# A two-layer mixer and mixture-of-experts block: the third scan quarter moved ahead, and two gate chunks of layer 2 multiplied in plain fp32

## What was changed

In both layers the third quarter's scan (`scan(2)`) stands ahead of the normalisation and gating of `ho` and of the copy `turned(3)` on VectorE. In layer 2, gate chunks 0 and 1 leave the list of divided weights: ScalarE's two high parts and GpSimd's two low parts go, and TensorE's `gate(0)` and `gate(1)` take the raw fp32 form.

```diff
         def divided(l):
...
-            early = tuple((("gate", l, c), "lq" if c == 4 else "pT") for c in (0, 1, 3, 4, 5)) if l > 0 else ()
+            early = tuple((("gate", l, c), "lq" if c == 4 else "pT") for c in (3, 4, 5)) if l > 0 else ()
...
-                    for c in (0, 1, 3, 4, 5):
+                    for c in (3, 4, 5):
                         low_by_pool("gate", l, c)
...
                 evac(hv, ("hv", l), by(256))
-                if l > 0:
-                    high_part("gate", l, 0)
                 act.activation(hgs, by(256)(full(act, "hg", l)), ACT.Sigmoid).then_inc(S("hg_sig"), 1)
...
                 gate(0)
-                if l > 0:
-                    high_part("gate", l, 1)
                 for i in range(2):
...
                 turned(1)
+                scan(2)
                 dve.wait_ge(S("ho_rms"), L)
                 ho8 = ho.rearrange("p b (h k) -> p (b h) k", k=HG_K)
                 ins = dve.tensor_tensor(ho8, full(dve, "ho", l)[:, :].rearrange("p (g k) -> p g k", k=HG_K),
...
                 dve.tensor_tensor(ho, ho, hgs, ALU.mult).then_inc(S("ho_ready"), 1)
                 turned(3)
-                scan(2)
                 turned(5)
                 scan(3)
```

## The program it belongs to

```python
for l in range(DEPTH):
    proj = h @ w_in[l]
    u, hq, hf, hi, hg, cq, ckv, kidx, widx, gates = jnp.split(proj, split_at, axis=-1)
    y_ssm = s5_branch(u, ...)
    y_hg = hgrn2_branch(hq, hf, hi, hg, ...)
    y_att = dsa_branch(cq, ckv, kidx, widx, ...)
    g = jax.nn.sigmoid(gates.astype(jnp.float32)).reshape(bsz, seq, N_BRANCHES, D_MODEL)
    mixed = g[:, :, 0] * y_ssm + g[:, :, 1] * y_hg + g[:, :, 2] * y_att
    mix_out = mixed.astype(h.dtype) @ w_o[l]
    h = layer_norm(DEEPNORM_ALPHA * h + mix_out, ln_g[l, 0], ln_b[l, 0])
    ...
# in s5_branch: 16 groups of 64 complex states, a linear recurrence over the tokens
_, _, h_re, h_im = lax.associative_scan(_ssm_combine, (ar, ai, bu_re, bu_im), axis=1)
# in hgrn2_branch: normalised output times silu of a gate
o = rms_norm(o, norm_g).reshape(bsz, seq, HGRN_WIDTH) * jax.nn.silu(g_out.astype(f32))
```

## Where the time went without the edit

| what | value |
|---|---|
| median of 3 runs | 1679.96 us (1674.95 to 1680.15) |
| the profiled execution, its own time | 1676.65 us |
| its span in the trace | 1674.8 us |
| TensorE busy | 1640.2 us (98%) |
| VectorE / ScalarE / GpSimd busy | 1355.4 / 986.5 / 305.9 us |
| VectorE's four scans in layer 1, start to end of each | 6.7, 10.1, 8.0, 10.0 us |
| GpSimd's work on a quarter beside them | none beside the first; the whole of quarter 0 beside the second scan; the end of quarter 1 beside the third; quarter 2 beside the fourth |

### Profiler output for the unedited kernel

One profiled execution on the slowest core, in us unless ns is written; L12 is line 12 of the kernel. 1 busy time (PEld: TensorE's weight loads), 2 busy tenths in 40 slices (PEclk: granted clock), 3 DMA queues, 4 the chain that ended last, 5 costly groups with the idle time before them and its releaser, 6 DMA issues.

```text
span 1674.8 us, 22649 instructions
## 1 busy us (share of the span) xinstructions
PE 1640.2 (98%) x8865; PEld 1395.6 (83%) x8865; DVE 1355.4 (81%) x1228; ACT 986.5 (59%) x863; POOL 305.9 (18%) x390
## 2 busy tenths in 40 slices
PE   8999999999999999999999999999999999999997
PEld 8887879999898878788888888888888888888885
DVE  4778884454577988788999888898888998989997
ACT  4215424534332543577777777777777777777774
POOL 7827310790423641000000000000000000000000
PEclk9999999999999999899999999999999999999999
DMA  9442366555444235699999899999999999999992
GB/s 285 136 134 64 126 220 208 193 184 177 130 130 150 79 118 185 233 379 371 351 368 386 319 365 376 363 365 372 335 370 370 358 364 336 365 376 363 369 375 109
DMA packets 224885, 454.63 MB, mean 271 GB/s; under 512 B 7338, under 2 KB 69852, under 8 KB 224780
## 3 DMA queue, kind: packets, MB, share of 16 engines
q1 hardware_dynamic: 223168, 448.33, 75.4%
q0 software_dynamic: 1504, 4.82, 1.0%
q10 hardware_dynamic: 108, 0.03, 0.0%
HBM read 452.09 MB, written 1.05 MB: 271 GB/s over the span
## 4 chain that ended last, share of the span: by engine, by line
PE 89%; DVE 6%; POOL 2%; ACT 1%; issue 1%; POOLq 0%; DVEq 0%
PE bank L1085 85%; PE bank L1568 1%; PE bank L1324 1%; PE bank L1170 1%; ACT prob L922 0%; DVE h_att L1800 0%; POOL sp L759 0%; PE bank L1652 0%; POOL him L764 0%; POOL hre L758 0%; PE bank L1334 0%; DVE xi L1864 0%; DVE lk L1784 0%; DVE lq L1783 0%; DVE xr L1861 0%
## 5 line engine op out<-in xcount | busy, mean ns | idle before, releaser
L1712 DVE TENSOR_TENSOR split<-raw,split 128x2048 fp32r<-128x2048 f32 x336 | 767.7, 2293 | 88.9 <-ACT split L824 84.4
L824 ACT ACTIVATE split<-raw 128x2048 fp32r<-128x2048 f32 x336 | 646.5, 1924 | 189.2 <-PE bank L1085 189.2
L1085 PE MATMUL bank<-split,xe_h 128*128 128x512 f32 x1792 | 575.0, 393 | 1.1 <-DVE xe_l L2054 1.1
L1085 PEld LDWEIGHTS bank<-split,xe_h 128*128 128x128 f32 x1792 | 336.4, 188 | 72.3 <-DVE split L1712 2.0
L1085 PE MATMUL bank<-split,xe_l 128*128 128x512 f32 x896 | 349.0, 390 | 0.0
L1085 PE MATMUL bank<-split,et_h 128*128 128x512 f32 x896 | 286.3, 390 | 0.0
L676 POOL TENSOR_SCALAR stat<-stat 128x1 f32<-128x1 f32 (+1 forms) x10 | 2.6, 261 | 1158.0 <-DVE stat L2149 982.6
L1085 PEld LDWEIGHTS bank<-split,et_h 128*128 128x128 f32 x896 | 168.2, 188 | 34.7
L1085 PEld LDWEIGHTS bank<-split,xe_l 128*128 128x128 f32 x896 | 168.4, 188 | 33.4
L1085 PE MATMUL bank<-split,et_l 128*128 128x512 f32 x448 | 174.4, 389 | 0.0
L1704 DVE TENSOR_TENSOR split<-raw,split 128x2048 fp32r<-128x2048 f32 x33 | 79.1, 2401 | 81.3 <-ACT split L816 81.3
(11 more groups left out here) (424 smaller groups left out, 2387.7 us busy)
## 6 DMA issues: line engine op xcount, KB each, us to landing
raw<-in_moe_w_gate_dram SPq DMA_DIRECT2D x112, 1024.0 KB, 7.1
raw<-in_moe_w_up_dram SPq DMA_DIRECT2D x112, 1024.0 KB, 7.3
raw<-in_moe_w_down_dram SPq DMA_DIRECT2D x112, 1024.0 KB, 6.7
raw<-in_w_in_dram SPq DMA_DIRECT2D x36, 1024.0 KB, 5.2
raw<-in_ffn_w_gate_dram SPq DMA_DIRECT2D x11, 1024.0 KB, 5.4
raw<-in_ffn_w_up_dram SPq DMA_DIRECT2D x11, 1024.0 KB, 5.5
raw<-in_ffn_w_down_dram SPq DMA_DIRECT2D x11, 1024.0 KB, 5.3
raw<-in_w_o_dram SPq DMA_DIRECT2D x8, 1024.0 KB, 5.2
```

Of the source, the lines that this page charges most:

```text
L824: act.activation(whi[(N_SPLIT + j) % SPLIT], raw[s], ACT.Copy).then_inc(S("hi_full"), 1)
L1085: ins = pe.matmul(dst, lhs, rhs, start=start, stop=stop)
L1712: dve.tensor_tensor(wlo[m], raw[s], whi[m].bitcast(F32), ALU.subtract).then_inc(S("lo_full"), 1)
```

## Timing with the edit

The kernel needs nearly the same time, 0.26% more.

| | before | changed |
|---|---|---|
| median | 1678.34 us (20 runs, 1671.82 to 1682.05) | 1681.59 us (20 runs, 1679.41 to 1685.73) |
| ratio to before | | 1.0026, 95% interval 1.0018 to 1.0035 |
| profiled execution, its own time | 1676.65 us | 1682.59 us |

What follows compares the result with a forecast made beforehand. The prediction took TensorE to bound the kernel where the change acts. Gates at +1.3 us and the scan at +1.2 us summed to +2.5 us (0.15%) on 1679.96 us, giving 1682 us, range 1676 to 1688 us.

Steps and rivals of the forecast that it cites:

- the scan's term: VectorE's third scan, both layers: filling idle time starts the next scan up to 2.5 us earlier, yet +0.6 us per layer, +1.2.
- The chain to gate chunk 8: TensorE, each layer: turned(3) behind the scan starts chunk 8 3.4 to 5.4 us late; 3.35 us spare leaves 0 to 2.
- The length of the scan: VectorE's moved third scan, running beside GpSimd's second quarter, takes 8 to 10 us, as the table's scans did.
- The gate chunks: Layer 2, chunks 0 and 1 raw: four halves add 2.2 us on TensorE, waits of 0.44 and 0.46 go; net +1.3 us.

## Afterwards

### Why the prediction was right on the whole, and wrong in the scan's term

Forecast was 1682 us, in 1676 to 1688, and most likely within 0.3% of before; measured were 1681.6 us and +0.26% (0.18 to 0.35). The time fits better than the reasoning: the forecast rise was 2.5 us (0.15%), below the measured interval, on a median of before of 1679.96 us that 20 runs put at 1678.34. That the sum still came so near is luck: the median of before was 1.6 us too high, and the two parts, forecast at 1.2 us (scan) and 1.3 us (gates), cost 3.0 and 4.2 us alone but only 4.4 us together.

**The main cause.** The third scan, moved ahead, puts 11.4 us of VectorE's work in front of the `ho` product and of the copy `turned(3)`, which free the two PSUM banks that TensorE writes next. TensorE waits 7.5 us for the product in layer 2, in place of 3.3 us for GpSimd's last states; in layer 1, with the scan's move alone, it waits 7.3 us. With the scan behind the `ho` products and that copy on ScalarE, the raw gate chunks kept, the kernel took 1677.9 us in place of 1681.6; with the gate chunks divided as before it took 1674.5 us in this order, under the 1677.3 us of before. With the scan's move alone it took 1681.1 us.

**The chain to gate chunk 8 (the step that failed).** The forecast named one bank, that of `turned(3)`, with chunk 8 3.4 to 5.4 us late and +0.6 us a layer. It missed the other: the first state product shares a bank with `ho`, and this product, 1.9 us or more, and four transposes stand between that bank and chunk 8. Measured from the first exponentiation, chunk 8 was 7.4 us late in layer 1 and 9.4 us in layer 2. Of the 9.4, 3.35 came back as the wait for GpSimd that was gone, and 1.7 because the last state product ran in 1.9 us and not 3.6; left are about 4.3 us, as the stretch from the first exponentiation to the last `mixed_l` subtraction shows (100.5 against 96.2 us). When one of the banks was made free, the other still held: the move alone with that copy on ScalarE took 1680.8 us, with only the `ho` products ahead of the scan 1680.4 us. This last kernel and that of 1674.5 us differ only in the copy, which VectorE does behind the scan in the one and ScalarE in the other, and their third scans take 9.4 us each: these 6 us are that bank's.

**The length of the scan.** 8 to 10 us were forecast, as the scans before; it took 11.4 us in both layers, against 8.0 us for the same scan before, so 3.4 us of the delay are the longer scan. All four recurrences now run beside GpSimd's second quarter: a pair takes 3.2 to 3.3 us, against 1.3 us for each of this quarter's pairs before. The Trainium skill, "SBUF — State Buffer", section "SBUF: two separate sides", says that VectorE and GpSimd share a pair of ports as an exclusive lock, held for a whole instruction, also where VectorE's has two SBUF inputs and GpSimd's reads SBUF; the trace agrees in that both slow each other: GpSimd's product with the cosines beside these recurrences takes 1.64 us, against 1.26 us before.

**The gate chunks.** +1.3 us was forecast: 2.2 us for four raw halves less 0.9 us of waits. The stretch from the first level to the first exponentiation of layer 2 shows just that: 72.5, 72.6 and 72.5 us in the three traces with raw chunks, 71.2 to 71.3 us in the five with divided. The runs don't agree with it, nor with each other: raw chunks alone took 1682.1 us against 1677.3 (ratio 1.0025, 1.0012 to 1.0038); with the scan behind the `ho` products and the copy on ScalarE they added 3.5 us (1677.9 against 1674.5), and with the scan moved ahead only 0.5 us (1681.6 against 1681.1). The mean granted clock of the runs was lower with the raw chunks, 0.9869 (12 runs) against 0.9894 (35 runs) of before, and 0.9864 against 0.9890 where they added 3.5 us. That they draw more falls of the clock fits this, but wasn't isolated and stays open.

**Why the parts do not add up.** Alone they cost 3.0 (0.8 to 5.4) and 4.2 us (2.0 to 6.4), together 4.4 (3.0 to 5.9), so that they overlap at all isn't clear of the noise; the traces give a reason why they may. TensorE's clock fell to half for 10 to 14 us in one layer, both or neither, also where the layer's code was that of before. With the third scan where it was, this cost 3.7 us (99.9 us for layer 1's stretch with the raw chunks alone, 96.2 before). Where TensorE would wait for VectorE's `ho` product anyway, it costs nothing: with the scan moved alone, the stretch took 100.1 us without such a fall and 98.5 us with one. So by these traces a layer without a fall loses 4 us by the move, and one with a fall gains about 1 us (98.5 and 98.6 against 99.9 us). The runs fit this: before, those with a mean clock of 0.992 took 1675.9 us on average (7 runs), of 0.990 and 0.991 1675.6 us (9), of 0.988 1679.4 us (11), of 0.985 1681.8 us (3); the changed kernel took 1682.0 us at 0.988 (11) and 1681.6 us at 0.990 to 0.991 (6). That the move hides falls is read from single traces and these groups; it was not switched on and off.

### What to carry to other kernels

Before filling an engine's idle time with work from further down, list everything behind it in program order that another engine waits for, by its PSUM bank as well as by its data; here 2.5 us of VectorE's idle time was filled at the price of 7.5 us of TensorE's. The filler belongs behind such a release, or the release goes to an engine that is free: here one bank was mended in each way, and both together turned a loss of 3 us into a gain of 3, while either alone gained under 1 us. And one trace is one execution: a cost read from it holds for the state its clock was in, so look at the granted clock of the stretch before comparing two.

### What the runs showed of the hardware

TensorE's granted clock fell to half (1.2 in place of 2.4 GHz) while the engine was busy without a gap: 13.00 of 13.00 us at clock 0.50 in layer 1 of the changed kernel, 11.00 of 11.00 us at 0.57 with the raw chunks alone. Seven of the eight traces have at least one such fall, at 131 to 147 us or 556 to 573 us, of 10.2 or 13.7 us, and the trace of before has none there; what the engine did ahead of it was a run of ten or more us at the full clock, also without a gap (12.00 of 12.00 us at 1.00 before 132 us in the trace of before, where no fall followed). The fall after a wait is the other kind: after 7.5 us idle the state product took 3.60 us, at 0.50, against 1.91 us. All eight traces also hold 10 to 17 us of half clock between 667 and 698 us, where TensorE has short gaps (32.38 of 35.00 us busy at 0.80 from 665 to 700 us before), so the mean clock of a run isn't a count of the falls in the mixers alone. The Trainium skill, "TensorE: Matmul & The Clock Gate", section "Part 1: The HAM clock gate (the "warmup" mystery)", has two levels, and activity that releases the lower one; the trace agrees with it on the fall after idle time, while the falls of a busy engine are seen here beside it, with no cause shown.
